# The squares of the third norm are summed on GpSimd before one product with ones

### What is the reference?

```python
def rmsnorm(x, g):
    xf = x.astype(jnp.float32)
    y = xf * lax.rsqrt(jnp.mean(xf * xf, axis=-1, keepdims=True) + EPS)
    return (y * g.astype(jnp.float32)).astype(x.dtype)

def half_swiglu(x, g, w_in, w_out):
    h = rmsnorm(x, g)
    gate, up = jnp.split(h @ w_in, 2, axis=-1)
    return x + 0.5 * ((jax.nn.silu(gate) * up) @ w_out)

# layer(x, hist, p): D_MODEL 1024, D_FF 2816, 4 x 4096 prompt rows, 16 x 32 sample rows
    x = half_swiglu(x, norm_ffn1, ffn1_w_in, ffn1_w_out)          # first norm
    h = rmsnorm(x, norm_mix)                                      # second norm
    u, q, k, v, ga, gb = jnp.split(h @ w_in, SPLITS, axis=-1)
    ...                                                           # pooling branch ya, attention branch yb
    g_a = jax.nn.sigmoid(ga + b_gate[0])
    g_b = jax.nn.sigmoid(gb + b_gate[1])
    x = x + (g_a * (ya @ w_pool_proj) + g_b * (yb @ w_attn_proj)) @ w_out
    x = half_swiglu(x, norm_ffn2, ffn2_w_in, ffn2_w_out)          # third norm
```

### What was edited?

For the third norm alone, GpSimd adds the eight squared tiles of a group: seven additions, the first of two bf16 tiles, the partial sums in a float32 buffer, the last into a bf16 buffer. Each addition waits for the one before. TensorE then makes one product with the matrix of 1/1024 per group, behind output tile 8g+2 (the last group's behind the first step of the feed-forward block). ScalarE's squares wait for GpSimd's additions to free a buffer, the Ln moves behind the square of one tile later, and VectorE's normed tiles run 11 output tiles behind in place of 10.

```diff
@@ -180,6 +180,10 @@
     rst, cur = many("rstd", 2, [128, GW], F32, cur)
     m0 = cur
 
+    sqa, e = at("sqa", [128, GW], F32, scr + NSQ * GW * 2)
+    sqb, e = at("sqb", [128, GW], BF16, e)
+    assert e <= scr + (NSQ + 3) * GW * 2
+
     PT, e = many("PT", 2, [128, 3, 512], BF16, scr)
     yt, e = at("yt", [128, 4, 128], BF16, e)
     tg, e = at("tg", [128, GW], F32, e)
@@ -283,6 +287,7 @@
     US = signal("u_sample")
     SA = signal("sample_added")
     SD = signal("sample_window")
+    SS3 = signal("squares_summed")
     KP = signal("sample_keys")
 
     COL = signal("colv_in", 16)
@@ -348,6 +353,14 @@
 
         def stat(k, g, kc):
             n = MN[g] if k == 3 else GW
+            if k == 3:
+                pe.wait_ge(SS3, g, KC - 1)
+                if g:
+                    pe.wait_ge(LN, 3, g - 1)
+                else:
+                    pe.wait_ge(LN, 2, NG - 1)
+                T.matmul(ps[:, 7, 0:n], lhsT=cb[:, 0, :], rhs=sqb[:, 0:n], start=True, stop=True).then_inc(*ST(3, g, KC - 1))
+                return
             t = sqx[kc] if k == 1 else sqt[kc % NSQ]
             pe.wait_ge(CO, "ones")
             pe.wait_ge(SQ, k, g, kc)
@@ -378,8 +391,7 @@
                         for kc in range(4 * j - 4, 4 * j):
                             stat(1, g + 1, kc)
                     if f == 2 and qi == 0 and j == 0 and g == 0:
-                        for kc in (6, 7):
-                            stat(3, NG - 1, kc)
+                        stat(3, NG - 1, None)
                 else:
                     g, m = a, b
                     js = QUARTERS[qi]
@@ -598,8 +610,8 @@
                 mm = T.matmul(ps[:, x % 6, 0:n], lhsT=w[:, c, 128 * (m % 2):128 * (m % 2) + 128], rhs=mT[g][:, c, :],
                               start=(c == 0), stop=(c == 7))
             mm.then_inc(*MO(x))
-            if x >= 2:
-                stat(3, (x - 2) // 8, (x - 2) % 8)
+            if x % 8 == 2 and x > 8:
+                stat(3, x // 8 - 1, None)
         pe.wait_ge(XO, 8 * NG - 1)
         ffn(2)
 
@@ -618,8 +630,10 @@
                     act.wait_ge(RE, 1, 3, g, kc)
                 else:
                     act.wait_ge(XO, 8 * g + kc)
-                if g or kc >= NSQ:
+                if k == 2 and (g or kc >= NSQ):
                     act.wait_ge(ST, k, g - (kc < NSQ), (kc - NSQ) % KC)
+                elif k == 3 and (g or kc >= NSQ):
+                    act.wait_ge(SS3, g - (kc < NSQ), max((kc - NSQ) % KC, 1))
             S.activation(out=t[:, 0:n], in_=X[g][:, kc, lo:lo + n], func=AF.Square).then_inc(*SQ(k, g, kc))
 
         def rstd(k, g):
@@ -737,7 +751,7 @@
 
         for x in range(8 * NG):
             square(3, x // 8, x % 8)
-            if x % 8 == 1 and x > 8:
+            if x % 8 == 2 and x > 8:
                 rstd(3, x // 8 - 1)
         rstd(3, NG - 1)
         order = [(a, b) for kind, _, a, b in ffn_steps(2) if kind == "gu"]
@@ -781,8 +795,8 @@
                     if f == 1 and qi == 0 and g + 1 < NG and j in (3, 4):
                         for kc in range(4 * j - 12, 4 * j - 8):
                             normed(1, g + 1, kc)
-                    if f == 2 and i <= 5:
-                        for x in (28 + 2 * i, 29 + 2 * i):
+                    if f == 2 and i <= 6:
+                        for x in range(27 + 2 * i, min(29 + 2 * i, 8 * NG)):
                             normed(3, x // 8, x % 8)
                 else:
                     g, m = a, b
@@ -961,9 +975,9 @@
             dve.wait_ge(XRE[g], "x")
             V.scalar_tensor_tensor(out=xs, in0=ps[:, x % 6, 0:MN[g]], scalar=0.5, in1=xs, op0=ALU.mult,
                                    op1=ALU.add).then_inc(*XO(x))
-            if x >= 10:
-                dve.wait_ge(XO, x - 10)
-                normed(3, (x - 10) // 8, (x - 10) % 8)
+            if x >= 11:
+                dve.wait_ge(XO, x - 11)
+                normed(3, (x - 11) // 8, (x - 11) % 8)
         ffn(2)
 
     def window(g, c):
@@ -1102,6 +1116,23 @@
         for c in range(8):
             pool.wait_ge(PB, 5 * c + 4)
             load(BB + c + NSLOT)
+        for x in range(8 * NG):
+            g, kc = x // 8, x % 8
+            n = MN[g]
+            if kc == 0:
+                continue
+            pool.wait_ge(SQ, 3, g, kc)
+            if kc == 1:
+                if g:
+                    pool.wait_ge(SS3, g - 1, KC - 1)
+                pool.wait_ge(TB, 39)
+                pool.wait_ge(PD, 39)
+            else:
+                pool.wait_ge(SS3, g, kc - 1)
+            if kc == KC - 1 and g:
+                pool.wait_ge(ST, 3, g - 1, KC - 1)
+            G.tensor_tensor(out=(sqb if kc == KC - 1 else sqa)[:, 0:n], in0=(sqt[0] if kc == 1 else sqa)[:, 0:n],
+                            in1=sqt[kc % NSQ][:, 0:n], op=ALU.add).then_inc(*SS3(g, kc))
         pool.wait_ge(MO, 8 * NG - 1)
         for i in range(4):
             load(BO + i + NSLOT)
```

### What does the profiler show before the change?

The page is one execution under the profiler, slowest core; times in us unless marked ns, Lnnn a source line. Parts: engine busy times, 40 slices in busy tenths (PEclk is TensorE's granted clock), DMA queues, the critical chain, the costliest instruction groups (busy, mean ns, idle before and its releaser), DMA issues.

```text
span 1513.3 us, 23147 instructions; the slowest of 8 cores (1510.5 to 1513.3 us)
## 1 busy us (share of the span) xinstructions
PE 1439.8 (95%) x8317; PEld 788.5 (52%) x8317; DVE 626.2 (41%) x1191; ACT 388.3 (26%) x638; POOL 129.2 (9%) x202
## 2 busy tenths in 40 slices
PE   4788999999999988996999999999999999999999
PEld 1344555555555545553777555545555555555554
DVE  1324523522532276554666444465253252243225
ACT  3341011011011255664555222243101101100110
POOL 1001000000000006734000000000000000000000
PEclk9889999999999999998999999999999999999999
DMA  9706051051002232206111452205512304100005
GB/s 214 173 0 89 17 81 32 1 82 31 15 15 40 43 164 80 35 15 93 26 29 29 118 147 42 51 27 79 89 28 38 61 15 63 35 15 1 1 22 209
DMA packets 43727, 88.81 MB, mean 59 GB/s; under 512 B 25472, under 2 KB 27072, under 8 KB 42336
## 3 DMA queue, kind: packets, MB, share of 16 engines
q0 software_dynamic: 16464, 48.14, 19.9%
q1 hardware_dynamic: 27152, 39.18, 8.0%
HBM read 114.97 MB, written 18.38 MB: 88 GB/s over the span
## 4 chain that ended last, share of the span: by engine, by line
PE 92%; DVE 3%; ACT 2%; issue 2%; DMA 1%; POOL 0%; DVEq 0%; ACTq 0%; SPq 0%; POOLq 0%
PE ps L374 42%; PE ps L393 21%; PE ps L455 5%; PE ps L547 4%; PE ps L575 4%; PE ps L581 4%; PE ps L598 3%; DVE hT L763 2%; PE ps L558 2%; PE ps L356 1%; PE ps L516 1%; PE ps L480 1%; DMA X<-xin 1%; ACT rstd L635 1%; PE ps L442 1%
## 5 line engine op out<-in xcount | busy, mean ns | idle before, releaser
L374 PE MATMUL ps<-hT,ring 128*128 128x448 bf16 (+1 forms) x3520 | 662.0, 351 | 26.8 <-DVE hT L763 25.9
L374 PEld LDWEIGHTS ps<-hT,ring 128*128 128x128 bf16 x3520 | 347.1, 99 | 339.4 <-issue 43.5
L777 DVE TENSOR_TENSOR Abuf<-ps,sl 128x448 bf16<-128x448 f32 (+1 forms) x220 | 134.4, 611 | 528.0 <-PE ps L374 508.6
L393 PE MATMUL ps<-Abuf,Wo 128*128 128x448 bf16 (+1 forms) x1760 | 330.9, 347 | 0.0
L649 ACT ACTIVATE sl<-ps 128x448 bf16<-128x448 f32 (+1 forms) x220 | 117.3, 534 | 754.2 <-PE ps L374 753.9
L393 PEld LDWEIGHTS ps<-Abuf,Wo 128*128 128x128 bf16 x1760 | 172.2, 98 | 150.7
L796 DVE SCALAR_TENSOR_TENSOR X<-ps,X 128x448 f32<-128x448 f32 (+1 forms) x320 | 195.6, 611 | 118.4 <-PE ps L393 115.3
L982 POOL DMA_DIRECT2D ring<-wst x71 | 38.2, 541 | 1089.7 <-PE ps L374 767.2
L455 PE MATMUL ps<-hT,ring 128*128 128x448 bf16 (+2 forms) x480 | 93.8, 346 | 0.0
L763 DVE SCALAR_TENSOR_TENSOR hT<-X,colv,rstd 128x448 bf16<-128x448 f32 (+1 forms) x120 | 76.5, 669 | 26.0 <-ACT rstd L637 26.0
L455 PEld LDWEIGHTS ps<-hT,ring 128*128 128x128 bf16 x480 | 47.4, 99 | 38.7
(11 more groups left out here) (95 smaller groups left out, 782.2 us busy)
## 6 DMA issues: line engine op xcount, KB each, us to landing
ring<-wst POOLq DMA_DIRECT2D x63, 512.0 KB, 5.8
Wo<-wo POOLq DMA_DIRECT2D x12, 768.0 KB, 14.6
X<-xin SPq DMA_DIRECT2D x10, 896.0 KB, 31.2
xsp<-X SPq DMA_DIRECT2D x5, 1792.0 KB, 5.8
X<-xsp SPq DMA_DIRECT2D x5, 1792.0 KB, 18.8
y_out<-X SPq DMA_DIRECT2D x6, 896.0 KB, 3.6
ring<-wst POOLq DMA_DIRECT2D x8, 384.0 KB, 7.2
Wo<-wo POOLq DMA_DIRECT2D x4, 512.0 KB, 19.1
```

Source lines behind the costliest of these rows:

```text
L374: mm = T.matmul(ps[:, bk, 0:n], lhsT=w[:, kc, 128 * half:128 * half + 128], rhs=hT[:, kc, c0s[g]:c0s[g] + n], start=(kc == 0), stop=(kc == ...
L393: mm = T.matmul(ps[:, bk, 0:n], lhsT=Wo[qi % 2][:, jj, 128 * m:128 * m + 128], rhs=Abuf[:, jj, c0s[g]:c0s[g] + n], start=(jj == 0), stop=( ...
L777: V.tensor_tensor(out=Abuf[:, j - QUARTERS[qi][0], c0s[g]:c0s[g] + n], in0=ps[:, ffn_bank[f, kind, qi, a, b, 1], 0:n], in1=slt[i % 3][:, 0:n],
```

### How long did it take before?

| | |
|---|---|
| time, median of 3 runs | 1687.8 us (1515.09 to 1802.6) |
| time of the profiled execution | 1514.32 us |
| its span, slowest core | 1513.3 us (cores 1510.5 to 1513.3) |
| mean granted TensorE clock | 0.985 to 0.986 |
| TensorE busy | 1439.8 us (95%) |
| VectorE busy | 626.2 us (41%) |
| ScalarE busy | 388.3 us (26%) |
| GpSimd busy | 129.2 us (9%) |

### Faster or slower?

The edit saved 0.68% of the run time.

| | before | after |
|---|---|---|
| time, median | 1601.44 us (1514.92 to 1802.6, 4 runs) | 1504.66 us (1504.23 to 1505.38, 4 runs) |
| span of the profiled execution | 1513.3 us | 1503.4 us |
| TensorE busy | 1439.8 us | 1433.7 us |
| VectorE busy | 626.2 us | 633.5 us |
| GpSimd busy | 129.2 us | 163.7 us |

The ratio of after to before is 0.9932 (95% interval 0.9918 to 0.9947). Some executions, of the kernel before and of the kernels of the experiments, lie far above the others, with a lower granted clock on some cores; this ratio and the times told in the text leave them out, while a few near 1530 to 1537 us stay in the ratios of the experiments and widen their intervals. Two of the four of before stand at 1515 us, so the change gains about 10 us, 0.7%.

The account below looks back on a forecast made before the run. TensorE was taken to set the pace of the stretch; 6.3 us of removed products and 3.7 us of stalls sum to 10 us, giving 1505 us from the profiled 1514 us, range 1501 to 1512 us.

Parts of the forecast that it names:

- The price of a product: On TensorE in the output projection, one statistic product costs 0.19 us, a narrower one about 0.14; removing 35 saves 6.3 us.
- The stalls: At group boundaries TensorE's first statistic product waits for Ln; four stalls, 4 times 0.6 and 1.3 us, go: 3.7 us.
- GpSimd keeps up: A GpSimd addition takes about 1.13 us, 1.25 with its wait, against TensorE's 1.51 us for an output tile.
- VectorE stays hidden with less idle time: VectorE's two operations of an output tile need 1.22 us, under TensorE's 1.51 us, so they stay hidden.
- The slow case: Mixed bf16 and float32 additions take 2.2 us; all 40 tiles run at GpSimd's pace, 88 us for 69, giving 1533 us.

### Why the prediction held, and the step of it that failed

**The main cause.** The change takes 35 of 40 statistic products, the small products with the matrix of 1/1024, off TensorE, which sets the pace of this stretch, and with them four waits for ScalarE's Ln. With the single product of each group repeated eight times in the changed kernel, and all else kept, the time rose from 1504.7 to 1511.1 us (medians; the trace shows 6.2 us of products), so the removed products are worth 6.2 to 6.4 us. With only ScalarE's Ln moved ahead of a square in the old kernel, the stretch of the output projection became 3.0 us shorter (68.66 to 65.64 us), and one wait was left, 0.5 us and 0.16 us in the slower product behind it: the waits are worth 3.7 us. The forecast added 10 us from these two, 1505 us, and the kernel took 1504.7. In the stretch itself the products (seven at 0.14 us, 27 at 0.19; the last lies behind it) and the waits make 9.8 us, and it became 9.4 us shorter (68.66 to 59.22 us); 0.3 us of the difference of 0.4 is a longer wait at its end, told below. The spans say the same within their scatter: 9.9 us between the slowest cores, 9.2 to 9.4 us between the medians of the four cores of a die.

**The price of a product.** The prediction took it from the gap between two output tiles: a tile's eight products last 1.51 us and the tiles follow one another at 1.70 us, so one more product is 0.19 us. Its own record says 0.35 us, since the records of pipelined products overlap. The changed kernel's chain shows 0.19 us for it, and 0.14 us for the narrow one (320 columns). Right.

**The stalls.** They were read from one subtraction: a group of eight tiles took 14.2 us, eight times 1.70 is 13.6, so 0.6 us stood still, and 1.28 us more at the first group, where ScalarE has an ACT_TABLE_LOAD of 1.28 us ahead of Ln. That gave 3.7 us. The listed waits of the old kernel sum to only 3.1 us; the product behind each of the four waits takes 0.35 us instead of 0.19, which makes the 0.6. The subtraction of starts, not the list of waits, has the whole price. Right.

**GpSimd keeps up.** An addition was put at 1.13 us from one of like size, and takes 1.03 us in the changed kernel, under the 1.51 us of a tile. The sum of a group was said to be ready 2.7 us after its last tile, with TensorE asking at 4.5 us. In the trace tile 23 ends at 1002.6 us (three tiles of 1.51 us before the statistic product at 1007.12), and the last addition ends at 1005.49 us, 2.9 us later. No product waited for a sum, that of the last group included, where up to half a microsecond was allowed for: its last addition ended at 1030.06 us and the product stands at 1030.73. Right, with 1.6 us to spare in a group.

**VectorE stays hidden with less idle time.** This is the step that failed, though it cost only 0.3 us: its price of a tile on VectorE was too low, and VectorE did not stay wholly hidden. It took VectorE's two operations of a tile, the normed tile (input of the feed-forward block) at 0.68 us and the residual addition at 0.62 with a small overlap, from the old kernel at 1.22 us, and left out that GpSimd would now read SBUF beside them. In the changed kernel the normed tile takes 0.91 us on the mean (983 to 1038 us), so that by an estimate from these rows the two take some 1.45 of the 1.51 us of an output tile. VectorE's timeline of the changed kernel, and GpSimd's:

```profile
1009.88 0.68 DVE L777 SCALAR_TENSOR_TENSOR hT<-X,colv,rstd 128x448 bf16<-128x448 f32 x1 [0.33 <-ACT rstd L651]
...
1011.01 0.98 DVE L777 SCALAR_TENSOR_TENSOR hT<-X,colv,rstd 128x448 bf16<-128x448 f32 x1
1011.95 0.62 DVE L976 SCALAR_TENSOR_TENSOR X<-ps,X 128x448 f32<-128x448 f32 x1
1012.49 1.05 DVE L777 SCALAR_TENSOR_TENSOR hT<-X,colv,rstd 128x448 bf16<-128x448 f32 x1
```

```profile
1010.48 1.04 POOL L1134 TENSOR_TENSOR sqa<-sqa,sq 128x448 f32<-128x448 f32 x1 [0.64 <-ACT sq L637]
1012.03 1.03 POOL L1134 TENSOR_TENSOR sqa<-sqa,sq 128x448 f32<-128x448 f32 x1 [0.51 <-ACT sq L637]
```

The normed tiles (line 777) end at 1011.99 and 1013.54 us; the additions that were under way when they began end at 1011.52 and 1013.06 us, both times 0.47 to 0.48 us earlier. The same distance, 0.47 to 0.50 us, is found, from 983 to 1040 us on one core, behind all 14 wide normed tiles (448 columns) that start inside an addition with a record of its own, and behind all 14 such tiles with the additions set beside the old kernel; a tile that starts outside one, as at 1009.88 us, takes 0.68 us. So the longer tile is one that stood until the addition had ended. The 0.48 us is 0.2 us less than the tile takes alone. The residual addition (line 976) has one input in PSUM and keeps its 0.62 us beside the same additions. By the Trainium skill, "SBUF — State Buffer", section "Who interferes with whom", a VectorE instruction with two inputs in SBUF contends with a GpSimd instruction that reads SBUF, and one with at most one such input, outside the two-port modes, does not; this trace agrees with both, at 0.91 against 0.68 us for the first kind and 0.62 against 0.62 for the second. The same section's "Issue order, not op shape, decides who blocks" agrees too, in that it is the VectorE instruction started during an addition that is the longer one; and with every addition made twice, additions that started 0.1 to 0.3 us into a normed tile took 1.30 to 1.43 us in place of 1.03.

The stretches 997 to 1011 us, the old kernel first (length, then busy time of TensorE, its weight loads, VectorE, ScalarE and GpSimd, then the granted clock):

```profile
997.00:1011.00 14.00, 13.58 (x73) 6.94 (x71) 9.36 (x17) 5.43 (x10) 0.00 (x0) 1.00 0.01 1
997.00:1011.00 14.00, 14.00 (x76) 7.24 (x75) 13.36 (x20) 6.80 (x12) 8.71 (x9) 1.00 0.00 1
```

VectorE is busy 13.36 of 14 us, where it had been busy 9.36. TensorE, which writes to six output banks in turn, never waited for it within the projection. At the seam to the feed-forward block TensorE waits for the very last residual addition, and that wait grew from 0.9 to 1.2 us on every core: 0.3 us of the gain lost. The timeline fits the longer tiles as its cause. The last residual addition starts at 1027.43 us, right behind a normed tile of 0.92 us; at 0.68 us it would by this reading have started 0.24 us sooner. No run shows that step by itself. The prediction had allowed up to half a microsecond at another place, the wait for the last group's sum, where nothing was lost; that its total came out all the same owes something to luck. With the additions set beside the old kernel, unused, the normed tiles took 0.80 us, the wait at the seam stayed at 0.9 us and the kernel took 1514.4 to 1515.2 us, beside 1514.7: contention alone, with little of a price. By an estimate from these rows, had the normed tile grown by as much again (to 1.14 us, and 1.68 us with the residual addition and their overlap of 0.08), VectorE would have passed the 1.51 us of a tile and set the pace; that was not tried.

**The slow case.** It was said that additions of 2.2 us would give 1533 us, with all tiles at GpSimd's pace through the four square buffers. Additions of mixed types took 1.03 us, so it did not come. With each addition made twice, which costs GpSimd 1.9 us a tile of 320 columns and 2.4 to 3.1 us a tile of 448, the time was 1536 us. That the size was near is in part luck, for the mechanism was only half right: TensorE waited 19.7 us for the sums, once a group, and lost some 8 us more at a lower clock after the waits (four stretches of 8 or 16 products took 3.00, 5.77, 2.83 and 5.49 us, where they take 1.51 or 3.03), which the forecast did not have.

### What carries over to other kernels?

Where TensorE sets the pace, a small product counts at its interval (0.19 us here), and also for the waits that come with it; read both from the distance between equal pieces of the chain, not from durations or the list of waits. Before handing work to GpSimd, look at which VectorE instructions beside it have both inputs in SBUF, and count them longer, here by a third on the mean and for each by what is left of the addition when it starts. VectorE, at 41 to 42% over the kernel, was at 67% in 14 us of this stretch before the change and at 95% after it, so the room beside a change is read from its own stretch.

### What did the runs show that was not expected?

Beside additions on GpSimd a VectorE instruction of 0.68 us (448 columns) took up to 1.34 us in the changed kernel and one of 0.54 us (320 columns) 1.39 us. The additions, made twice and back to back, rose from 1.03 to as much as 1.43 us themselves, so either side can be the one that stands. An addition took the same 1.03 us with bf16 and with float32 operands. And with the additions made twice, a wait of 3.4 us on TensorE was followed by three microseconds at a granted clock of 0.50 (the level of 1.2 GHz) and then 1.00 again (2.4 GHz), while the waits of 0.4 to 1.8 us in the kernel before left it at 1.00.
